# The MLP of a hybrid decoder layer as seven products of half matrices in two token groups

## The chip, the core and the metric

The kernel runs on one core of a Trainium2 chip. The core has five engines with instruction queues of their own: PE (TensorE, the matmuls), ACT (ScalarE), DVE (VectorE), POOL (GpSimd) and SP (SyncE, which mainly issues DMAs); PEld is PE's loading of weights. They meet through semaphores. Matmul results land in PSUM, 8 banks of 512 fp32 columns; everything else stands in SBUF, 128 partitions wide. The metric is device time in microseconds (us).

## What is computed

The reference is one inference step of a decoder layer for 1024 prompt tokens and 64 sample tokens (8 sequences of 8), model width 1024, hidden width 4096, in fp32. Cut to what matters here:

```python
def layer(x, c, lw, lb, s0, past):
    mod = (jax.nn.silu(c) @ lw['ada_w'] + lw['ada_b'])[:, None, :]
    sh1, sc1, gt1, sh2, sc2, gt2 = jnp.split(mod, N_MOD, axis=-1)
    h = rmsnorm(x, lw['n1_pre']) * (1.0 + sc1) + sh1
    y, new_state = token_mixer(h, lw, lb, s0, past)
    x = x + gt1 * rmsnorm(y, lw['n1_post'])
    h = rmsnorm(x, lw['n2_pre']) * (1.0 + sc2) + sh2
    u = jnp.square(jax.nn.relu(h @ lw['w_up'])) @ lw['w_down']
    x = x + gt2 * rmsnorm(u, lw['n2_post'])
    return x, new_state
```

The token mixer is the first part of the kernel; the MLP, the line with `w_up` and `w_down`, the second.

## The kernel before

Tokens lie along the columns, T = 1088 of them; channels lie along the partitions, 128 a tile, so KD = 8 tiles of the model width. Each fp32 operand of a large product is split in a high and a low part (ACT rounds the high part, DVE subtracts it from the value to have the low part), and the product is made of three matmuls: high by high, high by low, low by high.

The MLP goes over the hidden width in NMB = 8 blocks of MB = 512. A block has UT = 4 up units and 4 down units. An up unit is one tile of 128 hidden channels for all 1088 tokens: 8 input tiles × 3 split products × 3 pieces of columns (288, 512, 288), at L272, 72 matmuls. ACT takes the relu out of PSUM (L1140) and squares it to the high part `u_hi` (L1142); DVE squares the relu again (L1655) and subtracts the high part (L1658), which gives `u_lo`. A down unit (L2238) is two tiles of the model width from the 4 hidden tiles of the block: again 72 matmuls. ACT copies the result out (L1156) and POOL adds it to `yT` (L835), the sum over the blocks. Weights come in units of 512 KB through `w_raw`, two in turn, ACT makes the high part (`w_hi`, L254), DVE the low part (`w_lo`, L260), one unit ahead of PE. Blocks 1 to 6 are a hardware loop on every engine; block 7's down part is written out in pieces of 512, 256 and 320 columns (L2259), with DVE adding each piece to `yT` (L1672, L1677).

Before the MLP, the out projection (L2132) runs token tile by token tile. Each tile of 128 tokens is normalised, added to x (the sum is x1), normalised again and turned back to channels by PE (L2187 is the first up unit's pieces, run between these). x1 is kept in a scratch tensor in DRAM. At the end, `yT` is turned to tokens (PE, L2269), squared and summed (ACT, L1174), POOL makes the reciprocal root (L790, L792), DVE scales (L1684) and adds x1 (L1690; for two tiles POOL, L843), and SP stores the tile (L588).

The order on each engine is the order in which its program is written; nothing is rearranged later. An engine that waits holds all that stands behind it in its program.

## Time and profile before

| | |
|---|---|
| median of 3 runs | 2028.32 us (2026.79 to 2036.25) |
| span of the profiled execution | 2028.2 us |
| PE busy | 1907.2 us (94%), 12832 matmuls |
| DVE busy | 697.8 us (34%) |
| ACT busy | 599.7 us (30%) |
| POOL busy | 387.4 us (19%) |
| PE's share of the chain that ended last | 82%; L272 42%, L2238 17% |
| mean granted clock of PE | 0.985 |

Busy is time in which the engine ran at least one instruction; matmuls are pipelined, so a busy PE may still not be at its peak. The chain that ended last is found from the last instruction backwards, at each step to what released it. Instructions that follow each other on one engine can overlap at their ends: a duration is then longer than the step from one start to the next, and the step is what the engine is occupied. The granted clock is given as a share of 2.4 GHz; its two levels are 2.4 and 1.2 GHz.

### The profile page before, as it was taken

How to read it: one execution, taken by the hardware profiler on the slowest of the kernel's cores; microseconds unless marked ns; L12 is line 12 of the kernel's file. 1: busy time of each engine (PE TensorE's matmuls, PEld its weight loads, DVE VectorE, ACT ScalarE, POOL GpSimd, SP SyncE). 2: the span in 40 equal slices, each digit the busy share in tenths (PEclk: the TensorE clock that was granted, in tenths of full speed). 3: DMA queues.
4: the chain of work that ended last, by engine and by line, in shares of the span. 5: the costliest groups of instructions: out<-in, count | busy, mean ns of one | idle time of the engine just before them, and what ended most of it. 6: DMA issues, size and time to landing. Idle time of an engine off the chain costs nothing.

```text
span 2028.2 us, 32352 instructions
## 1 busy us (share of the span) xinstructions
PE 1907.2 (94%) x12832; PEld 1614.4 (80%) x12832; DVE 697.8 (34%) x907; ACT 599.7 (30%) x869; POOL 387.4 (19%) x427
## 2 busy tenths in 40 slices
PE   4988989789999999999999999999999999999987
PEld 2777867566898887777777778989899999999977
DVE  3634243444543552111113454222323132222235
ACT  5545444332332432011012232223222222222211
POOL 2222021232110112100000142303040303131202
PEclk9999999899999999999999999999999999999999
DMA  8111012287122023333231531211111111111132
GB/s 287 32 34 43 22 43 70 96 291 258 53 54 54 22 63 98 100 96 93 74 92 55 155 120 54 67 42 42 41 43 51 41 41 41 42 51 41 42 120 89
DMA packets 137685, 159.95 MB, mean 79 GB/s; under 512 B 10697, under 2 KB 111354, under 8 KB 136442
## 3 DMA queue, kind: packets, MB, share of 16 engines
q1 hardware_dynamic: 119568, 104.94, 16.8%
q0 software_dynamic: 15776, 46.68, 7.6%
q10 hardware_dynamic: 2250, 7.04, 1.0%
q8 instruction: 66, 1.08, 0.2%
q14 instruction: 25, 0.20, 0.0%
HBM read 142.72 MB, written 15.91 MB: 78 GB/s over the span
## 4 chain that ended last, share of the span: by engine, by line
PE 82%; DVE 4%; issue 3%; DMA 3%; ACT 3%; SPq 2%; POOL 1%; POOLq 1%; PEld 1%; ACTq 0%; DVEq 0%; PEldq 0%
PE psum L272 42%; PE psum L2238 17%; PE psum L2085 6%; PE psum L2132 4%; PE psum L1822 2%; PE psum L1835 1%; DMA work<-in_cache_k 1%; DVE nmax L1317 1%; ACT work L968 1%; PE psum L2187 1%; DMA work<-in_ada_w 1%; PE psum L1903 1%; SPq L452 1%; PE psum L2059 1%; PE psum L1897 1%
## 5 line engine op out<-in xcount | busy, mean ns | idle before, releaser
L272 PE MATMUL psum<-h_hi,w_hi 128*128 128x288 f32 (+1 forms) x1776 | 400.4, 334 | 3.9 <-DVE w_lo L260 2.9
L272 PE MATMUL psum<-h_hi,w_lo 128*128 128x288 f32 (+1 forms) x1776 | 394.0, 330 | 0.0
L272 PE MATMUL psum<-h_lo,w_hi 128*128 128x288 f32 (+1 forms) x1776 | 393.9, 330 | 0.0
L272 PEld LDWEIGHTS psum<-h_hi,w_hi 128*128 128x128 f32 x1776 | 269.3, 189 | 41.0 <-issue 10.1
L260 DVE TENSOR_TENSOR w_lo<-w_raw,w_hi 128x1024 fp32r<-128x1024 f32 x108 | 165.6, 1533 | 380.6 <-ACT w_hi L254 373.4
L272 PEld LDWEIGHTS psum<-h_lo,w_hi 128*128 128x128 f32 x1776 | 269.9, 188 | 28.4
L272 PEld LDWEIGHTS psum<-h_hi,w_lo 128*128 128x128 f32 x1776 | 269.8, 188 | 28.5
L835 POOL TENSOR_TENSOR work<-work 128x1088 f32<-128x1088 f32 x56 | 142.6, 2546 | 514.4 <-ACTq L1157 514.4
L2238 PE MATMUL psum<-u_hi,w_lo 128*128 128x288 f32 (+1 forms) x672 | 148.4, 328 | 0.0
L2238 PE MATMUL psum<-u_lo,w_hi 128*128 128x288 f32 (+1 forms) x672 | 148.4, 328 | 0.0
L2238 PE MATMUL psum<-u_hi,w_hi 128*128 128x288 f32 (+1 forms) x672 | 148.4, 328 | 0.0
L254 ACT ACTIVATE w_hi<-w_raw 128x1024 fp32r<-128x1024 f32 x108 | 113.7, 1053 | 79.0 <-DVEq L1553 68.8
L1156 ACT ACTIVATE work<-psum 128x1088 f32<-128x1088 f32 x56 | 60.5, 1080 | 234.5 <-PE psum L2238 234.5
L1655 DVE TENSOR_TENSOR work<-work 128x1088 f32<-128x1088 f32 x32 | 41.3, 1292 | 256.1 <-ACTq L1141 256.1
L2085 PE MATMUL psum<-mix,work 128*128 128x288 f32 (+1 forms) x384 | 121.2, 472 | 0.0
L1140 ACT ACTIVATE work<-psum 128x1088 f32<-128x1088 f32 x32 | 34.6, 1081 | 282.0 <-PE psum L272 273.8
L2238 PEld LDWEIGHTS psum<-u_hi,w_hi 128*128 128x128 f32 x672 | 101.8, 188 | 10.3
L2238 PEld LDWEIGHTS psum<-u_hi,w_lo 128*128 128x128 f32 x672 | 101.8, 188 | 10.2
L2238 PEld LDWEIGHTS psum<-u_lo,w_hi 128*128 128x128 f32 x672 | 101.7, 188 | 10.2
L2085 PEld LDWEIGHTS psum<-mix,work 128*128 128x128 f32 x384 | 71.6, 190 | 45.4 <-issue 33.6
L1550 DVE TENSOR_TENSOR work<-psum,work 128x1088 f32<-128x1088 f32 (+1 forms) x16 | 20.7, 1292 | 175.9 <-PE psum L2085 175.9
L1060 ACT ACTIVATE work<-psum 128x1088 f32<-128x1088 f32 x16 | 17.2, 1077 | 202.2 <-PE psum L272 202.2
(367 smaller groups left out, 2338.4 us busy)
## 6 DMA issues: line engine op xcount, KB each, us to landing
w_raw<-in_w_in SPq DMA_DIRECT2D x44, 512.0 KB, 3.9
work<-in_cache_k SPq DMA_DIRECT2D x64, 256.0 KB, 5.9
work<-in_cache_v POOLq DMA_DIRECT2D x64, 256.0 KB, 4.9
work<-in_ada_w POOLq DMA_DIRECT2D x32, 512.0 KB, 4.1
w_raw<-in_w_mlp_up SPq DMA_DIRECT2D x32, 512.0 KB, 4.0
w_raw<-in_w_mlp_down SPq DMA_DIRECT2D x32, 512.0 KB, 3.4
work<-in_ada_w SPq DMA_DIRECT2D x8, 1024.0 KB, 16.0
out<-work POOLq DMA_DIRECT2D x12, 512.0 KB, 4.2
```

The costliest lines, as they stand in the source:

```text
L254: nc.scalar.activation(w_hi[:, slot, :] if home is None else home, w_raw[:, slot, :], ACT.Copy)\
L260: nc.vector.tensor_sub(low, w_raw[:, slot, :], high.bitcast(F32)).then_inc(w_lo_ready, 1)
L272: last = nc.tensor.matmul(out[:, a:b], w, m[:, k, a:b], start=(k == 0 and w is wh and m is h_hi), stop=(k == KD - 1 and w is wl))
L835: nc.gpsimd.tensor_add(yT[:, j, :], yT[:, j, :], down[j % 2]).then_inc(down_free, 1)
L1140: ACTIVATE(relu[j % 2], acc((U_MLP + j) % 2), ACT.Relu).then_inc(acc_read, 1)
L1156: ACTIVATE(down[i], acc((U_MLP + i) % 2), ACT.Copy).then_inc(acc_read, 1)
L1550: v.tensor_mul(out, acc(j if first and dd == 0 else 1), gate).then_inc(br_read, 1)
L1655: v.tensor_mul(usq, relu[j % 2], relu[j % 2])
L1822: last = mm(bank(6, 0, P)[rows, :], f_vtok[:, kb, rows], probsT[j][:, kb, :], start=(kb == 0), stop=(kb == i))
L2085: last = mm(acc(j if first_pair and dd == 0 else 1)[:, a:b], w_br[:, 4 * j + k, :], mix[:, (G, 0)[j] + k, a:b], start=(k == 0), stop=(k == 3))
L2132: last = mm(psum[0:token_rows(s), y_out(s) + a:y_out(s) + a + 512], m[:, k, tok], w[:, a:a + 512], start=(k == 0 and m is h_hi and w is ou ...
L2238: product = mm(out[:, a:b], w, m[:, k, a:b], start=(k == 0 and w is wh and m is u_hi), stop=(k == UT - 1 and w is wl))
```

## The change

The MLP is rewritten. Tokens are taken in two groups g of 544 (512 prompt and 32 sample tokens), each in two halves of H = 272 columns. The hidden width is taken in NHB = 4 blocks b of 1024. The work is a list of NQ = 64 jobs. An up job ("U") makes two tiles of hidden channels for both halves of a group from all 8 input tiles; a down job ("D") makes two tiles of the model width for both halves from the 8 hidden tiles of a block. So each is a product of 2 × 2 cells, and it is computed by one level of Strassen's scheme in Winograd's form: seven products of cells and sums before and after, where the plain way has eight products. A product is 4 input tiles × 3 split products = 12 matmuls of 272 columns: 64 × 7 × 12 = 5376 matmuls.

Per job, the sums and parts that are needed are these.

- DVE, for the next job: four sums of weights (`weight_sum`, 128x512). For products five ahead: ACT the high part (`weight_high`, 128x512), DVE the low part (`weight_low`), seven each, into a ring of RING = 5.
- ACT copies the first product out of PSUM (`copy_out`), DVE adds the other six in seven additions of 128x272 (`output`); the last is followed by a drain. A down job of b > 0 then adds its four cells to `yT` (128x1088).
- After an up job, ACT does relu and square (`square`, 128x1088 each), DVE four sums of hidden cells (`combine`, 128x272), ACT high parts of 816 and 1088 columns (`up_high`), DVE the low parts of both (`up_low`). This is done in the job that follows; for the first up job of a block b > 0, which stands before the down jobs of block b - 1, the high and low parts come five jobs later. After the last up job of a group (`ends_up`) all of it is done at once, at the end of that job.
- PE has six banks in turn; a product waits for the bank of the product six before it. Product 1 of a job is read a second time by the second addition of step 5, so the next job's product 0 waits for that addition.

The weights pass twice, once for each group: 2 transfers of 512 KB per job, into two buffers in turn. The normalised input of the second group goes through a scratch tensor in DRAM and comes back during jobs 29 and 30. The sums of input cells are made by POOL for the first group, with its low parts shared by POOL and DVE, and by DVE for the second (jobs 29 to 32). x1 is stored straight into the outputs; the finished tiles (five in a group) are added to them by DMAs that POOL issues (`fin_store`). The first group's tiles are finished in jobs 32 to 34. POOL no longer adds down results. Outside the MLP, some semaphores are merged, the merged activations are split in two pieces, and the sample tile comes fifth in the token order.

```diff
--- before.py
+++ after.py
+        RING = 5
...
+        NQ = 16 * NHB
...
+        def job_list():
+            for g in range(2):
+                yield "U", g, 0, 0
+                for b in range(NHB):
+                    for p in range(1, 4):
+                        yield "U", g, b, p
+                    if b < NHB - 1:
+                        yield "U", g, b + 1, 0
+                    for p in range(4):
+                        yield "D", g, b, p
...
+        def finished_in(q):
+            for x in (q - 1, q - 5):
+                if x >= 0 and JOBS[x][0] == "U":
+                    _, g, b, p = JOBS[x]
+                    late = 5 if (p == 0 and b > 0) else 1
+                    if late == q - x and not (b == NHB - 1 and p == 3):
+                        return JOBS[x]
+            return None
...
+        def ends_up(q):
+            return JOBS[q][0] == "U" and JOBS[q][2:] == (NHB - 1, 3)
...
+            def load_weights(q):
+                kind, g, b, p = JOBS[q]
+                if q >= 2:
+                    sp.wait_ge(mw_lo, 7 * (q - 1))
+                for half in (1, 0):
+                    if kind == "U":
+                        at = P * (8 * b + 4 * half + p)
+                        src = w_up_v[:, :, at:at + P]
+                    else:
+                        at = P * (4 * half + p)
+                        src = w_dn_v[:, 8 * b:8 * b + 8, at:at + P]
+                    sp.dma_start(mw_raw[q % 2][:, half, :, :], src).then_inc(mw_landed[q % 2], 16)
...
+            def fin_store(g, f):
+                pool.wait_ge(fin_scaled, NF * g + f + 1)
+                dst = yp_v[:, 4 * g + f, :] if f < 4 else ys_v[2 * HS * g:2 * HS * (g + 1), :]
+                pool.dma_start(dst, fin_tok[g][f], accum_op=ALU.add).then_inc(fin_stored, 16)
...
+            def weight_high(n):
+                q, i = n // 7, n % 7
+                if i in (0, 3, 6):
+                    act.wait_ge(mw_landed[q % 2], 32 * (q // 2 + 1))
+                else:
+                    act.wait_ge(mw_summed, 4 * q + {1: 1, 2: 2, 4: 3, 5: 4}[i])
+                if n >= RING:
+                    act.wait_ge(prod_done, n - RING + 1)
+                ACTIVATE(ring_hi[n % RING], weight_of(n), ACT.Copy).then_inc(mw_hi, 1)
...
+            def copy_out(q):
+                act.wait_ge(prod_done, 7 * q + 1)
+                if q >= 2:
+                    act.wait_ge(dve_read, 8 * (q - 2) + 8)
+                    if JOBS[q - 2][0] == "U":
+                        act.wait_ge(u_squared, ups_by(q - 2))
+                ACTIVATE(job_copy[q % 2][:, C11, :], job_bank(7 * q), ACT.Copy).then_inc(act_cp, 1)
...
+            def square(q):
+                _, g, b, p = JOBS[q]
+                e = up_count(g, b, p)
+                act.wait_ge(dve_read, 8 * q + 8)
+                act.wait_ge(u_split, 2 * e)
+                ACTIVATE(u_new[:, 0:4, :], job_copy[q % 2], ACT.Relu)
+                act.drain()
+                ACTIVATE(u_new[:, 0:4, :], u_new[:, 0:4, :], ACT.Square).then_inc(u_squared, 1)
...
+                    if i == 0:
+                        copy_out(q)
+                        if q and JOBS[q - 1][0] == "U" and not ends_up(q - 1):
+                            square(q - 1)
...
+                    if i in (2, 4) and finished_in(q):
+                        up_high(finished_in(q), i == 4)
...
+                    if i == 6 and ends_up(q):
+                        square(q)
+                        up_high(JOBS[q], False)
+                        up_high(JOBS[q], True)
+                    if n + RING < 7 * NQ:
+                        weight_high(n + RING)
...
+            def weight_sum(q, j):
+                raw = mw_raw[q % 2]
+                dve.wait_ge(mw_landed[q % 2], 32 * (q // 2 + 1))
+                if j in (1, 3):
+                    dve.wait_ge(mw_summed, 4 * q + j // 2 + 1)
+                a, b, op = ((raw[:, 1, 0:4, :], raw[:, 1, 4:8, :], ALU.add), (w_sum[0], raw[:, 0, 0:4, :], ALU.subtract),
+                            (raw[:, 0, 0:4, :], raw[:, 1, 0:4, :], ALU.subtract),
+                            (raw[:, 0, 4:8, :], w_sum[1], ALU.subtract))[j]
+                v.tensor_tensor(w_sum[j], a, b, op).then_inc(mw_summed, 1)
+            def weight_low(n):
+                dve.wait_ge(mw_hi, n + 1)
+                v.tensor_sub(ring_lo[n % RING], weight_of(n), ring_hi[n % RING].bitcast(F32)).then_inc(mw_lo, 1)
...
+            def up_low(job, top):
+                _, g, b, p = job
+                e = up_count(g, b, p)
+                if top:
+                    dve.wait_ge(u_high, 2 * e + 2)
+                    v.tensor_sub(ut_l[p], u_new[:, 4:8, :], ut_h[p].bitcast(F32)).then_inc(u_split, 1)
+                else:
+                    dve.wait_ge(u_high, 2 * e + 1)
+                    v.tensor_sub(ub_l[p], u_new[:, 1:4, :], ub_h[p].bitcast(F32)).then_inc(u_split, 1)
...
+            def combine(job, part):
+                _, g, b, p = job
+                e = up_count(g, b, p)
+                dve.wait_ge(u_squared, e + 1)
+                if part >= 2:
+                    dve.wait_ge(u_combined, 4 * e + (1, 3)[part - 2])
+                dst, x, y = ((4, 0, 1), (5, 2, 0), (6, 2, 4), (7, 3, 6))[part]
+                v.tensor_sub(u_new[:, dst, :], u_new[:, x, :], u_new[:, y, :]).then_inc(u_combined, 1)
+            def output(q, i):
+                kind, g, b, p = JOBS[q]
+                n, cells, u2 = 7 * q, job_copy[q % 2], job_u2[q % 2]
+                out = yT[:, p, :, :] if kind == "D" and b == 0 else cells
+                dve.wait_ge(prod_done, n + i + 1)
+                if i == 2:
+                    dve.wait_ge(act_cp, q + 1)
+                    if g and kind == "D" and b == 0 and p == 0:
+                        dve.wait_ge(y_ready, NT + 1 + NF)
+                    v.tensor_add(u2, cells[:, C11, :], job_bank(n + 2)).then_inc(dve_read, 1)
+                if i == 3:
+                    v.tensor_add(out[:, C11, :], cells[:, C11, :], job_bank(n + 3)).then_inc(dve_read, 1)
+                    dve.wait_ge(dve_read, 8 * q + 1)
+                    v.tensor_add(cells[:, C12, :], u2, job_bank(n + 1)).then_inc(dve_read, 1)
+                if i == 4:
+                    v.tensor_add(cells[:, C21, :], u2, job_bank(n + 4)).then_inc(dve_read, 1)
+                if i == 5:
+                    dve.wait_ge(dve_read, 8 * q + 3)
+                    v.tensor_add(out[:, C12, :], cells[:, C12, :], job_bank(n + 5)).then_inc(dve_read, 1)
+                    dve.wait_ge(dve_read, 8 * q + 4)
+                    v.tensor_add(out[:, C22, :], cells[:, C21, :], job_bank(n + 1)).then_inc(dve_read, 1)
+                if i == 6:
+                    v.tensor_add(out[:, C21, :], cells[:, C21, :], job_bank(n + 6)).then_inc(dve_read, 1)
+                    dve.drain().then_inc(dve_read, 1)
+                    if kind == "D" and b:
+                        v.tensor_add(yT[:, p, :, :], yT[:, p, :, :], cells).then_inc(y_added, 1)
+                    elif kind == "D":
+                        dve.sem_inc(y_added, 1)
...
+                    if i in (0, 1, 3, 4) and q + 1 < NQ:
+                        weight_sum(q + 1, (0, 1, None, 2, 3)[i])
+                    if i >= 2:
+                        output(q, i)
+                    if i in (2, 3) and q and JOBS[q - 1][0] == "U" and not ends_up(q - 1):
+                        combine(JOBS[q - 1], 2 * i - 4)
+                        combine(JOBS[q - 1], 2 * i - 3)
+                    if i in (3, 5) and finished_in(q):
+                        up_low(finished_in(q), i == 5)
...
+                    if i == 6 and ends_up(q):
+                        for part in range(4):
+                            combine(JOBS[q], part)
+                        up_low(JOBS[q], False)
+                        up_low(JOBS[q], True)
+                    if n + RING < 7 * NQ:
+                        weight_low(n + RING)
...
+            def job_product(q, i):
+                job, n = JOBS[q], 7 * q + i
+                kind, g, b, p = job
+                out = job_bank(n)
+                pe.wait_ge(mw_lo, n + 1)
+                if n >= 6:
+                    old, o = (n - 6) // 7, (n - 6) % 7
+                    if o == 0:
+                        pe.wait_ge(act_cp, old + 1)
+                    else:
+                        pe.wait_ge(dve_read, 8 * old + (None, 6, 1, 2, 4, 5, 7)[o])
+                if kind == "U" and b == 0 and p == 0:
+                    if g:
+                        pe.wait_ge(hp_dve, 5 + i + 1)
+                    elif i in (3, 5):
+                        pe.wait_ge(hp_pool, {3: 1, 5: 2}[i])
+                    else:
+                        pe.wait_ge(hp_dve, {0: 1, 1: 2, 2: 3, 4: 4, 6: 5}[i])
+                if kind == "D" and p == 0 and i < 2:
+                    pe.wait_ge(u_split, 2 * up_count(g, b, 4) - 1 + i)
+                for k in range(4):
+                    for w, low in ((ring_hi, False), (ring_hi, True), (ring_lo, False)):
+                        last = mm(out, w[n % RING][:, k, :], moving(job, i, k, low),
+                                  start=(k == 0 and w is ring_hi and not low),
+                                  stop=(k == 3 and w is ring_lo))
+                last.then_inc(prod_done, 1)
```

The diff leaves out the removed functions, which are printed above. What stands on the engines at the start of a job: first DVE before, at the end of the loop and the start of block 7 (`relu_ready` and `w_hi_ready` are given by ACT, L1666 is the loop's branch):

```order
L260 TENSOR_TENSOR w_lo<-w_raw,w_hi 128x1024 [waits w_hi_ready]
L1666 REGISTER_ALU
L1666 COMPARE_AND_BRANCH
L260 TENSOR_TENSOR w_lo<-w_raw,w_hi 128x1024 [waits w_hi_ready]
L1655 TENSOR_TENSOR work<-work 128x1088 [waits relu_ready]
L1658 TENSOR_TENSOR u_lo<-work,u_hi 128x1088 [waits u_hi_ready]
```

DVE after, from the start of a job that follows an up job (L1855 is a sum of weights, L1859 a weight low part, L1910 to L1923 are output additions, L1899 the combinations, L1889 and L1886 the low parts of hidden cells; a region is a stretch of SBUF):

```order
L1855 TENSOR_TENSOR region4<-region2 128x512 [waits mw_landed0]
L1859 TENSOR_TENSOR region_r6<-region6,region_r6 128x512 [waits mw_hi]
L1855 TENSOR_TENSOR region4<-region4,region2 128x512 [waits mw_summed,mw_landed0]
L1859 TENSOR_TENSOR region_r1<-region2,region_r1 128x512 [waits mw_hi]
L1910 TENSOR_TENSOR region1<-region4,psum 128x272 [waits act_cp,prod_done]
L1899 TENSOR_TENSOR region4<-region4 128x272 [waits u_squared] x2
L1859 TENSOR_TENSOR region_r1<-region2,region_r1 128x512 [waits mw_hi]
L1855 TENSOR_TENSOR region0<-region2 128x512 [waits mw_landed0]
L1912 TENSOR_TENSOR region4<-region4,psum 128x272 [waits prod_done]
L1914 TENSOR_TENSOR region4<-region1,psum 128x272 [waits dve_read]
L1899 TENSOR_TENSOR region4<-region4 128x272 [waits u_combined,u_squared] x2
L1889 TENSOR_TENSOR region_r3<-region4,region_r2 128x816 [waits u_high]
```

Where three instructions stood for a unit, there are now a dozen and more in three of a job's seven steps, weights, output additions and combinations in turns. A down job that follows a down job, on DVE after, from its third step:

```order
L1910 TENSOR_TENSOR region1<-region4,psum 128x272 [waits act_cp,prod_done]
L1859 TENSOR_TENSOR region_r2<-region2,region_r2 128x512 [waits mw_hi]
L1855 TENSOR_TENSOR region0<-region2 128x512 [waits mw_landed1]
L1912 TENSOR_TENSOR region4<-region4,psum 128x272 [waits prod_done]
L1914 TENSOR_TENSOR region4<-region1,psum 128x272 [waits dve_read]
L1859 TENSOR_TENSOR region_r6<-region4,region_r6 128x512 [waits mw_hi]
L1855 TENSOR_TENSOR region6<-region2,region4 128x512 [waits mw_summed,mw_landed1]
L1916 TENSOR_TENSOR region4<-region1,psum 128x272 [waits prod_done]
L1859 TENSOR_TENSOR region_r6<-region4,region_r6 128x512 [waits mw_hi]
```

It has no combinations and no low parts of hidden cells. ACT before, at the same place (L1160 is the loop's branch):

```order
L1156 ACTIVATE work<-psum 128x1088 [waits down_free]
L1160 REGISTER_ALU
L1160 COMPARE_AND_BRANCH
L254 ACTIVATE w_hi<-w_raw 128x1024 [waits unit_done,raw_landed0]
L1140 ACTIVATE work<-psum 128x1088 [waits unit_done]
L1142 ACTIVATE u_hi<-work 128x1088
```

ACT after, at the place of the DVE piece above (L1346 copies out the first product, L1354 and L1356 are relu and square, L1278 makes a weight high part, L1338 the high part of three hidden cells):

```order
L1278 ACTIVATE region_r2<-region2 128x512 [waits prod_done,mw_landed0]
L1278 ACTIVATE region_r6<-region0 128x512 [waits prod_done,mw_summed]
L1346 ACTIVATE region4<-psum 128x272 [waits dve_read,prod_done]
L1354 ACTIVATE region4<-region4 128x1088 [waits u_split,dve_read]
L1356 ACTIVATE region4<-region4 128x1088
L1278 ACTIVATE region_r6<-region6 128x512 [waits prod_done,mw_summed]
L1278 ACTIVATE region_r1<-region2 128x512 [waits prod_done,mw_landed0]
L1338 ACTIVATE region_r5<-region4 128x816 [waits u_squared,prod_done]
```

Before, the weight high part of the next unit (L254) stands ahead of relu and square; now the two stand between the copy of the job's first product and the high part for the product five ahead, whose low part is the second instruction in DVE's piece.

## Rows read from the trace of the kernel before

**Rows 1.** The chain that ended last, of before: start us, us, what.

```profile
1218.98 3.16 PE psum L2187 x24
...
1417.59 48.64 PE psum L272 x288
1466.23 47.99 PE psum L2238 x288
...
1900.72 48.65 PE psum L272 x288
```

**Rows 2.** Busy time by stretch: us, engines busy (x instructions), PEclk, DMA share, GB/s.

```profile
1417.60:1514.20 96.60, 96.60 (x578) 87.36 (x578) 24.66 (x16) 25.48 (x24) 20.38 (x8) 1.00 0.14 44
1969.00:1975.40 6.40, 5.67 (x13) 4.46 (x14) 2.01 (x5) 0.00 (x0) 0.00 (x0) 0.50 0.01 3
2012.20:2028.20 16.00, 3.06 (x24) 2.56 (x24) 9.10 (x7) 3.34 (x6) 7.79 (x9) 0.74 0.35 127
```

**Rows 3.** Waits, 1247 to 1950 us: total us, times, longest us.

```profile
ACT work L1140 <- PE psum L272: 273.8, 30, 12.0
DVE w_lo L260 <- ACT w_hi L254: 266.9, 28, 9.9
```

**Rows 4.** Timeline of PE, last down stage: start us, us of the run, engine, line.

```profile
1984.04 0.28 PE L2259 MATMUL psum<-u_lo,w_hi 128*128 128x256 f32 x1
1984.16 0.28 PE L2259 MATMUL psum<-u_hi,w_lo 128*128 128x256 f32 x1
```

**Rows 5.** Timeline of DVE, three places, xcount a run of equal instructions.

```profile
1113.10 6.09 DVE L1530 TENSOR_TENSOR h_lo<-work,h_hi 128x1088 fp32r<-128x1088 f32 x5
...
1243.11 1.29 DVE L1655 TENSOR_TENSOR work<-work 128x1088 f32<-128x1088 f32 x1 [8.16 <-ACTq L1141]
1244.48 1.29 DVE L1658 TENSOR_TENSOR u_lo<-work,u_hi 128x1088 fp32r<-128x1088 f32 x1
1245.90 1.22 DVE L260 TENSOR_TENSOR w_lo<-w_raw,w_hi 128x1024 fp32r<-128x1024 f32 x1
...
1969.00 1.87 DVE L1672 TENSOR_TENSOR work<-work,psum 128x512 f32<-128x512 f32 x3
```

**Rows 6.** DVE instructions by line and shape, 1219 to 2028.2 us: xcount | busy us, mean ns.

```profile
L260 DVE TENSOR_TENSOR w_lo<-w_raw,w_hi 128x1024 fp32r<-128x1024 f32 x61 | 108.2, 1773 | 272.5 <-ACT w_hi L254 266.9 <-issue 4.6
...
L1672 DVE TENSOR_TENSOR work<-work,psum 128x512 f32<-128x512 f32 x8 | 5.3, 683 | 9.7 <-PE psum L2259 9.7
...
L1677 DVE TENSOR_TENSOR work<-work,psum 128x256 f32<-128x256 f32 x8 | 3.4, 422 | 5.3 <-PE psum L2259 5.1
```

**Rows 7.** ACT: three instructions of the timeline, then two groups by line and shape.

```profile
1241.87 1.08 ACT L1140 ACTIVATE work<-psum 128x1088 f32<-128x1088 f32 x1 [8.18 <-PE psum L2187]
1243.06 1.11 ACT L1142 ACTIVATE u_hi<-work 128x1088 fp32r<-128x1088 f32 x1
1244.08 1.04 ACT L254 ACTIVATE w_hi<-w_raw 128x1024 fp32r<-128x1024 f32 x1
...
L979 ACT ACTIVATE work<-psum 128x512 f32<-128x512 f32 x16 | 9.6, 598 | 15.1 <-PE psum L1835 14.5 <-issue 0.6
...
L979 ACT ACTIVATE work<-psum 128x256 f32<-128x256 f32 x16 | 6.2, 384 | 4.0 <-PE psum L1835 2.7 <-issue 1.2
```

**Rows 8.** POOL instructions by line and shape, 1219 to 2028.2 us.

```profile
L835 POOL TENSOR_TENSOR work<-work 128x1088 f32<-128x1088 f32 x56 | 142.6, 2546 | 514.4 <-ACTq L1157 514.4
```

**Rows 9.** DMA issues of the page: xcount, KB each, median us from issue to landing.

```profile
w_raw<-in_w_mlp_up SPq DMA_DIRECT2D x32, 512.0 KB, 4.0
w_raw<-in_w_mlp_down SPq DMA_DIRECT2D x32, 512.0 KB, 3.4
...
out<-work POOLq DMA_DIRECT2D x12, 512.0 KB, 4.2
```

**Rows 10.** Timeline of the tail, all engines: a square, the root on POOL, a scaling.

```profile
2013.51 1.02 ACT L1174 ACTIVATE work<-psum 128x1024 bf16<-128x1024 f32 x1 [2.32 <-PE psum L2269]
...
2015.10 0.57 POOL L792 TENSOR_TENSOR stat<-stat,half 128x1 f32<-128x1 f32 x1
...
2015.71 1.28 DVE L1684 SCALAR_TENSOR_TENSOR work<-psum,stat,work 128x1024 f32<-128x1024 f32 x1 [2.15 <-POOL stat L792]
```

**Rows 11.** Timeline of PE after a pause; in brackets the idle time before.

```profile
1969.73 0.80 PE L2259 MATMUL psum<-u_hi,h_lo 128*128 128x512 f32 x1 [4.15 <-DVE work L1672]
1970.32 0.63 PE L2259 MATMUL psum<-u_lo,h_lo 128*128 128x512 f32 x1
1970.75 1.05 PE L2259 MATMUL psum<-u_hi,h_lo 128*128 128x512 f32 x2
```

785 lines of the change are left out of this document (412 added, 373 removed).

## The prediction

> **What bounds the kernel now.** I read the chain of waits first, since it names what sets the end. Through the MLP it holds TensorE alone: an up stage of 48.64 us, a down stage of 47.99 us, so 96.6 us for one block of 512 hidden channels, and this pattern stands eight times between 1218.98 and the last block [rows 1]. The busy time by stretch says the same: in the 96.60 us of one block PE is busy 96.60 us at a granted clock of 1.00, DVE 24.66, ACT 25.48, POOL 20.38 [rows 2]. Then the waits: DVE stood 266.9 us on ACT's high parts and ACT 273.8 us on PE's accumulators [rows 3]. So the MLP is bound by PE, and DVE has some 72 us free in each block. The change buys PE columns with DVE work, and the question is whether DVE's 72 us are enough.
>
> The profiled execution has a span of 2028.2 us; the median of the runs shown is 2028.32, so a sum made against the span needs no correction.
>
> **PE.** Each job is seven products of 4 × 3 matmuls of 272 columns where eight would be the plain way. In the last down stage matmuls of 256 columns start 0.12 us apart [rows 4]; 24 matmuls of 288 columns take 3.16 us, 0.132 each [rows 1]. 272 lies halfway: 0.126 us. A product is 1.51 us, a job 10.6 us, 64 jobs 678 us, against 8 × 96.6 = 773 us before. PE alone would give back 95 us.
>
> **DVE, the price of it.** What an instruction occupies is read from starts, not from durations: three additions of 128x512 with a PSUM source take 1.87 us in all while one lasts 0.683, so they start 0.595 us apart; five of 128x1088 take 6.09 us while one lasts 1.29, so 1.20 us apart [rows 5, 6]. The line through both is 1.05 ns a column: 272 columns 0.34 us, 816 columns 0.91 us. A drain in between lengthens the step from 1.20 to 1.37 us [rows 5], so 0.2 us each. Per job DVE now does 4 weight sums and 7 weight low parts of 512 (11 × 0.595 = 6.55), 7 output additions of 272 (2.40) and a drain: **9.2 us**. After an up job come 4 combinations of 272 and a drain (1.6) and the two low parts of 816 and 1088 columns (2.1): 3.7 us. A down job of the later three hidden blocks adds 1.20 for the sum into yT. So jobs that carry an up job's rest take 12.9 us of DVE against 10.6 of PE; plain down jobs 10.4 against 10.6. With 64 jobs, 32 ups and 24 such sums, DVE has 589 + 118 + 29 = 736 us of work, against 678 of PE. **DVE becomes the bound**, and more than half of PE's 95 us goes to it. What speaks for cheaper DVE work: before, a low part of 1024 columns took 1.77 us on the mean because POOL's additions (2.55 us each) ran beside it, where 1.22 is what it takes alone [rows 5, 6, 8]; these POOL additions are gone in the new jobs. I have used undisturbed rows, so nothing more is to be gained from that.
>
> The Trainium skill, "VectorE: DVE Perf Modes", section "The DRAIN you can't avoid", says that the next Vector instruction does not start before the pipeline has emptied. The 1.87 us for three [rows 5] speak against it: by whole durations they would be 2.05. By that rule each instruction would cost some 0.09 us more; it is rival E below.
>
> **ACT, a wait that the change adds.** In the step that opens a job, ACT's order is: copy out of the first product, then (after an up job) relu and square of 1088 columns, and only then the high part that DVE's second instruction of the job needs; the last order fence of the change shows it. Count from T, the end of the second addition of step 5, because that addition frees the bank for the next job's first product. DVE goes on with the 1088 low part (1.20), a weight low part (0.60), the last output addition and its drain (0.54), a low part and a weight sum (1.20): at T + 3.54 it needs the high part. ACT: the first product ends at T + 1.6, its copy at T + 2.05 (0.42 for 272 columns, from 0.384 for 256 [rows 7]); relu may start with the drain at T + 2.34 and takes 1.19 to the next start; square 1.02; the high part of 512 columns 0.60 [rows 7] and a handover: T + 5.2. **DVE waits 1.65 us**, and everything behind it on DVE, low parts and output additions, waits too; PE waits for those. That stands in each job after an up job, 15 in each token group: 30 × 1.65 = 50 us. Its bounds: nothing, if relu overlaps more than I think, and 2.5 us each (75 us) where there is no 1088 low part in front of it.
>
> **Sum of a group.** Hidden blocks 1 and 2: 11.3 (the first up, no rest of an up but late low parts) + 3 × 14.55 + 13.7 (the first down, combinations without low parts) + 3 × 10.6 = 100.5 us each: longer than the 96.6 of before for the same work. Block 0 without its first up, where all four ups carry a rest: 4 × 14.55 + 12.5 + 31.8 = 102.5. Block 3: 11.3 + 2 × 14.55 + 31.8 + 17.5, since the last up's square, combinations, high and low parts are done in line and the first down waits some 7 us for them: 89.7. A group 393.2, both 786.4.
> - The first up of group 0 starts while the last tokens are normalised and POOL makes its input sums (1088 columns at 2.55 us each [rows 8], in a chain): between 10.6 and 25 us, I take 17. The first up of group 1: 10.6.
> - Group 1's input sums and low parts, 4 × 1.4 + 7 × 1.2 us on DVE: 13. Group 0's five finished tiles on DVE, 1.28 us each [rows 10] with drains, in jobs that are bound by DVE: 8.
> - Sum: 835 us from 1218.98, where the MLP's work begins to mix with the end of the out projection [rows 1]: 2054.
> - The tail: last sum into yT 1.8; transposes; five squares on ACT in a row of 1.2; 1.0 of POOL; scaling 1.28 [rows 10]; five DMAs issued by POOL one after another, and 4.2 to land [rows 9]: 20 us, where before 16.0 us followed the last product [rows 2]. The accumulating form of the DMA stands in no row; 2 to 10 us. 2074.
> - Clock: after 4.15 us of idle time PE restarted at a granted clock of 0.50 [rows 2, 11]. In the jobs after an up PE now idles 14.55 − 10.6 = 4 us. I take 4 us in all for it, since PE is not the bound there. **2078 us.**
>
> Weights are now loaded twice, two transfers of 512 KB per job, issued about 9 us before they are needed. One takes 3.4 to 4.0 us [rows 9]; cover ends if both together take over 9 us. I cost it at nothing; if the cover goes, each job loses the excess. The removed reload of x1 and POOL's additions lay beside PE and give nothing back. The merged semaphores cost nothing: they stand outside the MLP.
>
> **Rivals.**
> - **A, PE stays the bound (faster).** If DVE's occupancy of a 512 column instruction were under 0.39 us, a job with an up's rest would fit in 10.6 us. Then 1219 + 17 + 63 × 10.6 + 14 + 20 = about 1938. Against it: the 0.595 of [rows 5]. For it: only that no row shows these weight tiles as sources. 0.07.
> - **B, DVE bound, no wait on ACT.** The sum without the 50 us and the 4 of the clock: 2024, and 2008 if the small waits go too (736 of DVE work, 8 of start, 25 of pieces and tiles, 20 of tail). That is 'no change' in the main. It decides at ACT reaching the high part by T + 3.54. 0.20.
> - **C, the forecast**, 2045 to 2095: from a wait of 0.8 us in each of the 30 jobs to one of 2.2. 0.50.
> - **D, as C with PE at half clock after each pause.** The row after a pause of 4.15 us has 512 column matmuls 0.43 us apart, twice the full clock's [rows 11]. Then the first product takes 3.0 us in place of 1.5, its copy ends at T + 3.55, and ACT's chain 1.2 us later: 30 × 1.2 = 36 us more, 2110; up to 2135 if the third product, for which DVE waits too, is late as well. It decides at pauses of the length of that row. 0.15. The Trainium skill, "TensorE: Matmul & The Clock Gate", section "HAM oscillation — how this bites in real kernels", tells that a pause in every tile re-throttles every tile, which is this case; the trace shows the one pause and its 0.50.
> - **E, whole durations on DVE.** 1,350 instructions × 0.09 = 120 us, 2195. It decides at DVE's starts being 0.68 us apart for 512 columns. 0.03.
> - That the change doesn't do what it says (weights late in every job, 1 to 2 us × 64): 2140 to 2200. 0.05.
>
> **How the numbers follow.** The forecast is C's 2078. The range leaves out A, E, late weights, the upper quarter of D and the very end of B: 2010 to 2125. About 0.5% (10 us) is what a measurement can tell from no change. Faster than 2018: A and a fifth of B, 0.11. Within: most of B, 0.15. Slower: 0.74.
>
> **What would show it.** In the profile after: DVE busy near 90% of the MLP, PE busy 80 to 88% there; the chain of waits with DVE lines in place of PE; a wait of DVE's weight low part on ACT's weight high part some 30 times with about 1.6 us each; 512 column subtractions 0.6 us apart; jobs after an up of 14.5 us and plain down jobs of 10.6; the granted clock under 1.00 in the jobs after an up if D holds. PE busy near 99% in the MLP would make A right and my reading of the DVE rows wrong.

## The result and the profile after

The changed kernel takes 2139.14 us (median of 4 runs, 2136.89 to 2143.18) against 2029.46: 1.0526 times the time before, 95% interval 1.0498 to 1.0554. Slower was forecast, but by 2.5%, and 2139 lies above the range of 2010 to 2125. The profiled execution has a span of 2141.6 us; against the forecast of 2078 that is 63.6 us too long.

First the page of after, its span, its busy times and the chain that ended last by engine:

```profile
span 2141.6 us, 36101 instructions
PE 1881.7 (88%) x13608; PEld 1656.4 (77%) x13608; DVE 1247.3 (58%) x2132; ACT 833.3 (39%) x1351; POOL 261.6 (12%) x392
PE 47%; issue 25%; DVE 15%; ACT 3%; POOLq 2%; DMA 2%; DVEq 2%; POOL 1%; ACTq 1%; SPq 1%; PEld 1%; PEldq 0%
```

PE has 25 us less to do than before, DVE 550 us more. PE's share of the chain fell from 82% to 47%. The chain holds one "issue" piece of 376 us, in which POOL stood at a wait for the last sum into yT; it followed POOL there and says nothing of the MLP. So the waits of after must be read by themselves, here from 1250 to 2100 us: engine and line, what it waited for, us in total, times, longest us.

```profile
ACT region_r L1278 <- PE psum L2492: 182.5, 212, 6.4
ACT region L1346 <- PE psum L2492: 150.3, 62, 8.5
PEld psum L2492 <- DVE region_r L1859: 105.2, 39, 7.4
PE psum L2492 <- DVE region L1921: 93.3, 36, 7.2
DVE region_r L1859 <- ACT region_r L1278: 79.1, 67, 3.0
```

Before, DVE and ACT waited for PE [rows 3]; now PE waits for DVE, for weight low parts (L1859) and for the second addition of step 5 (L1921), which frees a bank. And DVE waits for ACT's weight high part. The busy time of one hidden block (block 1 of group 0: four up jobs, four down jobs), with the columns of [rows 2], beside the 96.60 us that a block of the same work took before:

```profile
1369.12:1474.45 105.33, 92.27 (x675) 91.32 (x674) 92.49 (x172) 51.48 (x81) 0.00 (x0) 0.92 0.30 80
```

DVE 92.49 us busy where it had 24.66, PE 92.27 where it had 96.60, and a granted clock of 0.92 where it had 1.00.

Every job has one addition that frees the next job's first bank (L1921). The prediction's T is its end; the table goes by its start, 0.43 us earlier, and the time from one to the next is the job's length. From the trace, in us, with the forecast beside it (U 3 is the up job with p = 3 of a block, D 0 the down job with p = 0; the two D 0 of the last block are those of group 0 and of group 1, and the first of them stands in the row below it too):

| job | forecast | after |
|---|---|---|
| U 1 of a block (D before it) | 11.3 | 11.45 to 11.49 |
| U 2 | 14.55 | 14.59 to 14.61 |
| U 3, U 0 of the next block | 14.55 | 15.77 to 15.89 in most |
| D 0 | 13.7; in block 0 12.5 | 13.8 to 14.5; in block 0 13.7, 14.3 |
| D 1 | 10.6 | 10.5, or 12.0 |
| D 2, D 3 | 10.6 | 10.51 to 10.57 |
| D 0 of the last block | 17.5 | 19.05, 19.57 |
| from the start of group 0's last D 0 to U 2 of group 1 | 110.0 | 110.6 |
| from 1219 to the end of the out projection | nothing | 14.2 |
| from there to the first T | 17 | 29.5 |
| all jobs from the first T to the last | 822 | 846.3 |
| from the last T to the end | 20 | 32.6 |

The 63.6 us are in four places: 14.2 ahead of the MLP, 12.5 at its start, 24.3 in the jobs, 12.6 in the tail. The first of them needs a word. The forecast counts from 1218.98, where the out projection of before ends; in after it ends at 1233.19. The out projection itself is not longer, nor is what stands ahead of it from PE's transposition of `mod_cols` on (816.50 us in before, 830.60 in after). Here both stretches, before and then after, columns as in [rows 2]:

```profile
816.50:1218.98 402.48, 401.04 (x2294) 311.35 (x2293) 110.05 (x96) 72.89 (x92) 64.32 (x78) 1.00 0.33 97
1110.45:1218.98 108.53, 107.35 (x490) 84.28 (x491) 58.92 (x48) 35.64 (x50) 36.93 (x40) 1.00 0.42 129
```

```profile
830.60:1233.19 402.59, 400.69 (x2294) 311.33 (x2293) 112.37 (x102) 73.99 (x103) 70.30 (x80) 1.00 0.33 98
1124.50:1233.19 108.69, 107.05 (x490) 84.25 (x491) 61.03 (x51) 36.76 (x56) 42.91 (x42) 1.00 0.44 135
```

So the 14 us are there before 830.60 already. The eleven kernels of this study that have the change are alike in that part, and in their traces they reach this point anywhere from 818.4 (e5) to 834.4 us (e1); the one trace of before reaches it at 816.5. What sets it, and whether the change has a share in it, is not shown. Below, what an edit of the MLP does is therefore read from the end of the out projection on, and not from times of the whole kernel alone.

The mechanism in the jobs is the forecast one, as the next fences show: DVE, then ACT, at the start of U 3 of block 1, which carries the rest of U 2 (columns as in [rows 5]).

```profile
1395.21 0.43 DVE L1921 TENSOR_TENSOR region<-region,psum 128x272 f32<-128x272 f32 x1
1395.56 1.29 DVE L1886 TENSOR_TENSOR region_r<-region,region_r 128x1088 fp32r<-128x1088 f32 x1
1396.76 0.69 DVE L1859 TENSOR_TENSOR region_r<-region,region_r 128x512 fp32r<-128x512 f32 x1
1397.37 0.43 DVE L1923 TENSOR_TENSOR region<-region,psum 128x272 f32<-128x272 f32 x1
1397.94 0.69 DVE L1859 TENSOR_TENSOR region_r<-region,region_r 128x512 fp32r<-128x512 f32 x1
1398.55 0.68 DVE L1855 TENSOR_TENSOR region<-region 128x512 f32<-128x512 f32 x1
1402.02 0.69 DVE L1859 TENSOR_TENSOR region_r<-region,region_r 128x512 fp32r<-128x512 f32 x1 [2.78 <-ACT region_r L1278]
```

```profile
1398.89 0.40 ACT L1346 ACTIVATE region<-psum 128x272 f32<-128x272 f32 x1 [4.25 <-PE psum L2492]
1399.18 1.10 ACT L1354 ACTIVATE region<-region 128x1088 f32<-128x1088 f32 x1
1400.35 1.11 ACT L1356 ACTIVATE region<-region 128x1088 f32<-128x1088 f32 x1
1401.37 1.14 ACT L1278 ACTIVATE region_r<-region 128x512 fp32r<-128x512 f32 x2
```

T, the end of the first row, is 1395.64. DVE has nothing left to do at 1399.15, T + 3.51 (forecast T + 3.54); the high part that it needs comes after relu (L1354) and square (L1356), at 1402, so that DVE waits 2.78 us. The steps from start to start are the ones that the prediction used: 512 columns 0.60 us, 272 columns 0.34, 1088 columns 1.20. What its sum did not have is in ACT's first row: the copy starts at T + 3.25, where the sum had T + 1.6. PE tells why, with the 84 matmuls of U 3 and then of U 0 (in brackets the idle time before the run), and with the stretch in which U 3's first product runs (columns as in [rows 2]):

```profile
1395.79 13.09 PE L2492 MATMUL psum<-region_r 128*128 128x272 f32 x84 [3.80 <-DVE region L1921]
1411.68 12.08 PE L2492 MATMUL psum<-region_r 128*128 128x272 f32 x84 [2.80 <-DVE region L1921]
```

```profile
1395.79:1398.65 2.86, 2.86 (x13) 2.86 (x13) 2.72 (x5) 0.00 (x0) 0.00 (x0) 0.50 0.00 0
```

Seven products take 10.6 us at full clock; after pauses of 3.80 and 2.80 us these take 13.09 and 12.08, and the first of U 3's takes 2.86 us at a granted clock of 0.50, not 1.51. U 2, before which PE pauses 0.6 us only, has no such product, and DVE's wait there is 1.50 us, where the prediction summed 1.65:

```profile
1386.13 0.69 DVE L1859 TENSOR_TENSOR region_r<-region,region_r 128x512 fp32r<-128x512 f32 x1 [1.50 <-ACT region_r L1278]
```

### The profile page after: what moved, and what is told of

The parts are those of the page before. It is cut to its first block, busy times and chain, and to the rows that moved or that the text cites. A ratio compares the mean times of both kernels' runs of the same rounds, so it can differ in the third digit from the quotient of the medians.

```text
span 2141.6 us, 36101 instructions
## 1 busy us (share of the span) xinstructions
PE 1881.7 (88%) x13608; PEld 1656.4 (77%) x13608; DVE 1247.3 (58%) x2132; ACT 833.3 (39%) x1351; POOL 261.6 (12%) x392
## 4 chain that ended last, share of the span: by engine, by line
PE 47%; issue 25%; DVE 15%; ACT 3%; POOLq 2%; DMA 2%; DVEq 2%; POOL 1%; ACTq 1%; SPq 1%; PEld 1%; PEldq 0%
PE psum L284 23%; PE psum L2366 6%; PE psum L2492 5%; DVE region_r L1859 4%; DVE region L1855 2%; PE psum L2104 2%; PE psum L2412 2%; PE psum L2117 1%; DVE nmax L1546 1%; ACT work L1108 1%; DVEq L1924 1%; POOLq L924 1%; DMA work<-in_cache_k 1%; PE psum L2185 1%; PE psum L2340 1%
## 5 line engine op out<-in xcount | busy, mean ns | idle before, releaser
L2492 PE MATMUL psum<-region_r 128*128 128x272 f32 x5376 | 738.7, 302 | 127.9 <-DVE region L1921 93.3
L2492 PEld LDWEIGHTS psum<-region_r 128*128 128x128 f32 x5376 | 728.5, 201 | 136.6 <-DVE region_r L1859 105.2
L1859 DVE TENSOR_TENSOR region_r<-region,region_r 128x512 fp32r<-128x512 f32 x448 | 310.4, 693 | 85.2 <-ACT region_r L1278 79.7
L1278 ACT ACTIVATE region_r<-region 128x512 fp32r<-128x512 f32 x448 | 271.6, 625 | 191.9 <-PE psum L2492 183.2
L284 PE MATMUL psum<-h_hi,w_hi 128*128 128x288 f32 (+1 forms) x1056 | 239.1, 335 | 1.8 <-issue 1.1
L284 PE MATMUL psum<-h_hi,w_lo 128*128 128x288 f32 (+1 forms) x1056 | 233.0, 329 | 0.0
L284 PE MATMUL psum<-h_lo,w_hi 128*128 128x288 f32 (+1 forms) x1056 | 233.0, 329 | 0.0
L1855 DVE TENSOR_TENSOR region<-region 128x512 f32<-128x512 f32 x256 | 179.9, 703 | 0.5 <-issue 0.2
L284 PEld LDWEIGHTS psum<-h_hi,w_hi 128*128 128x128 f32 x1056 | 159.3, 188 | 26.2 <-issue 10.1
L284 PEld LDWEIGHTS psum<-h_hi,w_lo 128*128 128x128 f32 x1056 | 160.0, 188 | 15.9
L1346 ACT ACTIVATE region<-psum 128x272 f32<-128x272 f32 x64 | 25.5, 398 | 151.1 <-PE psum L2492 151.1
```

Source lines behind the costliest of these rows:

```text
L284: last = nc.tensor.matmul(out[:, a:b], w, m[:, k, a:b], start=(k == 0 and w is wh and m is h_hi), stop=(k == KD - 1 and w is wl))
L1278: ACTIVATE(ring_hi[n % RING], weight_of(n), ACT.Copy).then_inc(mw_hi, 1)
L1855: v.tensor_tensor(w_sum[j], a, b, op).then_inc(mw_summed, 1)
L1859: v.tensor_sub(ring_lo[n % RING], weight_of(n), ring_hi[n % RING].bitcast(F32)).then_inc(mw_lo, 1)
L2492: last = mm(out, w[n % RING][:, k, :], moving(job, i, k, low), start=(k == 0 and w is ring_hi and not low), stop=(k == 3 and w is ring_lo))
```

## The experiments

The theory: in jobs that carry an up job's rest DVE is the bound, lengthened by a wait on ACT; PE's pauses in them lower its clock, which starts ACT's chain later; the start is long because DVE and POOL stretch each other's instructions; the tail because POOL takes turns between roots and stores. The rival for all of it: PE's shorter products gain nothing, or weights come late, and DVE's waits are only cover.

### Does PE gain anything: e8_pe_alone

```diff
-                v.tensor_sub(ring_lo[n % RING], weight_of(n), ring_hi[n % RING].bitcast(F32)).then_inc(mw_lo, 1)
...
-                        last = mm(out, w[n % RING][:, k, :], moving(job, i, k, low),
+                        last = mm(out, ring_hi[n % RING][:, k, :], moving(job, i, k, low),
```

> All of DVE's work on weights is left out: no weight sums, no weight low parts; PE multiplies the high part in the place of the low one, so that its matmuls, columns and order stay. What is left on DVE is 6.3 us in a job after an up, 2.6 to 3.8 in a down job. Theory (PE's own part of the change is worth 773 - 678 = 95 us, and DVE eats it): every job but those at the change of groups takes 10.6 us at a granted clock of 0.97 or more, and the time is 1950 to 1985. Rival (7/8 of the columns in short matmuls is no gain on PE, by banks, weights or DMA): jobs over 11.5 us and 2020 or more.

Measured: 1972.72 us against 2027.08 before on the same chip. All jobs take 10.51 to 10.59 us but for the first two (12.5 and 10.7), those around the change of groups and the last block's D 0 (19.1 and 19.4). Its busy times by stretch, columns as in [rows 2]:

```profile
1400.00:1500.00 100.00, 100.00 (x798) 100.00 (x797) 47.74 (x96) 58.68 (x92) 0.00 (x0) 1.00 0.38 104
```

So the forecast 10.6 us for seven products is right, and the products are worth what their columns say, if nothing has to be made for them. The weights, loaded twice, come in time at this faster pace too. The rival falls.

### How much of it is DVE's work: e4_no_weight_sums

```diff
-                    if i in (0, 1, 3, 4) and q + 1 < NQ:
-                        weight_sum(q + 1, (0, 1, None, 2, 3)[i])
```

> The four weight sums of each job are left out (the products take the unsummed weights, so 4 x 64 instructions of DVE fall away); PE, ACT and the DMAs do what they did. Theory (DVE is the bound in the jobs after an up, PE in plain down jobs): the jobs after an up lose 1.8 to 2.4 us each and then some by the clock, those of 11.5 us fall to 10.6, the plain down jobs stay at 10.5; 2139 to between 2050 and 2075. Rival (PE and its clock, or ACT, bind): at most 20 us.

Measured: 2049.85 us, 89 us less. Jobs after an up took mostly 12.8 to 13.5 us, U 1 10.7, plain down jobs 10.5. Taking away 2.4 us of DVE work in a job took 1.7 to 3.1 us from the jobs after an up, 0.8 from U 1 and nothing from the down jobs, where PE is the bound. All jobs together took 766.3 us, 80 less than in after; most of what else its time shows (10.7 us) stands ahead of the end of the out projection, which the edit doesn't touch. DVE's wait on ACT did not go: 121.0 us in 134 waits, since DVE now arrives earlier at the same high part. In jobs of 12.8 us DVE has 10.5 us to do; that the rest is ACT's order is for the next runs to show.

### ACT's order: e1_square_later and e9_act_order_2

```diff
                     if i == 0:
                         copy_out(q)
-                        if q and JOBS[q - 1][0] == "U" and not ends_up(q - 1):
-                            square(q - 1)
...
                     if n + RING < 7 * NQ:
                         weight_high(n + RING)
+                    if i == 0 and squares:
+                        relu(q - 1)
+                    if i == 1 and squares:
+                        square_of_relu()
```

> Only ACT's order is changed: the weight high part of a job's first step now stands ahead of the relu, that of the second step between relu and square. Theory (DVE is the bound, and it waits on ACT's high part behind relu and square): of the 79 us that DVE stood on L1278 at most 25 stay, the jobs after an up job fall from 14.6 and 15.9 us to 13.0 to 14.0, plain down jobs stay at 10.5, and the time falls from 2139 to between 2070 and 2090. Rival (DVE's waits are cover for something else, such as PE's half clock or weights that come late): the waits move to another line and the time stays within 10 us of 2139.

Measured: 2108.84 us, less of a gain than the 49 to 69 us expected; the jobs together took 808.4 us, 37.9 less: the jobs after an up went to 13.8 us (14.7 to 14.9 in some), DVE's wait on L1278's product from 79.1 to 39.9 us. The trace of this run shows DVE at the third step of a job waiting 0.7 us for the next weight high part, which on ACT now stood behind the high part of 816 columns of hidden cells. The wait had moved to the next work of the up job in front of a weight high part. So in e9 the weight high part was put ahead there too:

```diff
-                    if i in (2, 4) and finished_in(q):
-                        up_high(finished_in(q), i == 4)
...
                     if i == 1 and squares:
                         square_of_relu()
+                    if i in (2, 4) and finished_in(q):
+                        up_high(finished_in(q), i == 4)
```

> As e1_square_later, and in the third and fifth step of a job ACT makes the weight high part before the high part of hidden cells, not after it. Nothing else is changed. Theory (what was left of DVE's wait, 40 us, had only moved from the square to the next work of up jobs that stands in front of a weight high part on ACT): of the 40 us at most 12 stay, the jobs after an up fall from 13.8 to 12.9 to 13.2 us, which is DVE's own work, and the time from 2109 to between 2082 and 2096. Rival (the rest is PE's first product at half clock): the jobs stay at 13.7 to 13.9 and the time within 5 us of 2109.

Measured: 2089.05 us (2084.82 and 2093.28), 1.0289 times before (1.0246 to 1.0331). Most jobs after an up take 13.00 to 13.03 us; of the six U 0 that follow a U 3, five take 14.3, behind a first product at half clock. The wait and the busy times by stretch:

```profile
DVE region_r L1865 <- ACT region_r L1278: 22.7, 48, 1.8
```

```profile
1450.00:1550.00 100.00, 91.62 (x710) 90.67 (x709) 97.41 (x181) 54.05 (x84) 0.00 (x0) 0.98 0.31 85
```

13.0 us is DVE's own work as the prediction summed it (9.2 + 3.7 = 12.9), and DVE is busy 97.41 of 100 us; no rearrangement on ACT can take away the 12.9. The jobs together take 787.4 us, 58.9 less than in after (50 by the medians of the whole kernels). That is not ACT's wait alone. In U 2, which the clock leaves alone, a job went from 14.60 to 13.01 us, and these 1.6 us are what the prediction put down for the wait (1.65). In U 3 it went from 15.89 to 13.01, of which some 1.3 us are the slow first product (e7 below), gone here as well: PE's pause before it fell from 3.80 to 2.21 us. The pause's length alone does not decide it. U 3 and the U 0 behind it, each after 2.2 us, by the stretches of their first products (columns as in [rows 2]):

```profile
1482.57:1485.40 2.83, 2.83 (x22) 2.83 (x23) 2.69 (x5) 1.04 (x3) 0.00 (x0) 1.00 0.03 6
1495.57:1498.40 2.83, 2.83 (x12) 2.83 (x13) 2.69 (x5) 0.00 (x0) 0.00 (x0) 0.50 0.00 0
```

The expected "at most 12 us of wait" was too low: 22.7 are left, 5.3 of it in U 0, 4.3 at the change of groups, 4.2 in U 1, and the rest mostly in down jobs, where PE is the bound anyway.

### PE's clock: e3_pe_kept_warm and e7_warm_where_idle

```diff
+                    if i == 0 and q >= 4 and q not in range(32, 36) and JOBS[q - 1][0] == "U" and not ends_up(q - 1):
+                        for _ in range(20):
+                            tr(bank(7, 0, P), ident[:, :], ident[:, :])
```

> In the jobs after an up job (but for the first few and those around the first group's finish) PE makes 20 idle transposes of a constant, about 2.6 us, into a spare bank before the job's first product, so that it does not stand still for 3 to 4 us. Nothing else changes. Theory (after such a pause PE runs the first product at half clock, 2.85 us instead of 1.5, and ACT's chain and DVE start that much later): the granted clock in the MLP goes from 0.93 to 0.97 or more, the 15.9 us jobs fall to 14.6, those of 14.6 stay, and the time falls by 15 to 25 us to between 2114 and 2124. Rival (the first product is slow for another reason, its operands or banks): the jobs stay at 15.9 or grow, and the time is 2135 or more.

Measured: 2142.39 us, nothing gained, and yet not the rival: U 3 and U 0 fell from 15.88 to 14.60, and U 2 rose from 14.60 to 15.89. Before U 2 PE pauses 0.6 us only, so that the 2.35 us of filler stood in the way of its first product and cost what the clock had cost elsewhere. The filler was then kept to jobs with two ups before them:

```diff
+                            and [JOBS[q - 1][0], JOBS[q - 2][0]] == ["U", "U"]:
```

> As e3_pe_kept_warm, but the 20 idle transposes stand only where the two jobs before are up jobs; the second up job of a block, before which PE pauses about 1 us only, is left alone. Theory (half clock after the pause makes 15.9 us of 14.6): the 15.9 us jobs fall to 14.6, the second up jobs stay at 14.6, together 13 to 17 x 1.3 us: 2118 to 2124. Rival (the filler cannot win because the delayed first product and the slow one cost the same): within 4 us of 2139.

Measured: 2131.01 us, less of a gain than expected: the stretch from the first T to the last fell from 846.3 to 837.8. PE in U 3 and U 0 of block 1 in e7, which answer to the two rows of after above:

```profile
1390.14 10.78 PE L2492 MATMUL psum<-region_r 128*128 128x272 f32 x84 [1.62 <-DVE region L1921]
1400.76 2.34 PE L2522 MATMUL psum<-ident 128*128 128x128 f32 x20
1404.73 10.80 PE L2492 MATMUL psum<-region_r 128*128 128x272 f32 x84 [1.63 <-DVE region L1921]
...
1433.01 37.18 PE L2492 MATMUL psum<-region_r 128*128 128x272 f32 x282 [2.96 <-DVE region L1921]
```

With the pause cut to 1.6 us the seven products run through in 10.8 us where they had 13.09 and 12.08, and eleven of the twelve filled U 3 and U 0 are 14.59 or 14.60 us long: the forecast without the clock, 14.55. (The twelfth, U 0 behind block 0 of group 1, is 15.90; there 3.1 us of pause are left behind the filler.) D 0, filled too, has 13.68, the forecast 13.7, in block 0 too, where 12.5 was forecast: there the clock is not what makes the difference. The clock's price then shows one job later: before D 1, which has no filler, PE pauses 2.96 us (the last row), and D 1 took 12.02 to 12.04 us in five of six blocks, where after had that in two; in the sixth the pause was 2.97 and nothing ran slow. That is part of why 13 jobs × 1.3 us did not become 17 us; the last block's D 0, over 20 us here, is another.

### The start: e5_pieces_on_dve

```diff
-            first_pieces(T3, hp_raw[B22], b12_raw)
-            first_pieces(T2, hp_raw[B22], hp_raw[T1])
...
-            low_piece(B21)
-            low_piece(B22)
...
+            first_sum(T3, hp_raw[B22], b12_raw)
+            first_sum(T2, hp_raw[B22], hp_raw[T1])
...
+                        piece_low(0, B21)
```

What was to be explained, from after: busy times from 1219 on and, of that, from the end of the out projection on (columns as in [rows 2]), then instructions of DVE from its timeline.

```profile
1219.00:1262.60 43.60, 30.72 (x158) 26.92 (x156) 39.86 (x36) 20.62 (x30) 25.06 (x15) 0.88 0.37 109
1233.19:1262.65 29.46, 16.53 (x92) 15.30 (x91) 26.30 (x27) 15.21 (x22) 15.05 (x8) 0.83 0.45 125
```

```profile
1219.82 7.03 DVE L1855 TENSOR_TENSOR region<-region 128x512 f32<-128x512 f32 x4 [0.19 <-issue]
...
1234.39 3.42 DVE L1866 TENSOR_TENSOR region_r<-region,region_r 128x1088 fp32r<-128x1088 f32 x1 [0.19 <-ACT region_r L1286]
...
1242.74 3.62 DVE L1866 TENSOR_TENSOR region_r<-region,region_r 128x1088 fp32r<-128x1088 f32 x1
```

DVE is busy 39.86 of 43.60 us, and 26.30 of the last 29.46. Four weight sums take 7.03 us where four steps of 0.60 are 2.5, and low parts 3.4 and 3.6 where 1.3 is usual; POOL has instructions of 2.4 to 3.3 us running beside them.

> The first group's four input sums and the low parts of two of its pieces are made by DVE in place of POOL; nothing else changes. Theory (at the start DVE is the bound, 39.9 of 43.6 us busy, and its instructions are stretched by POOL's beside them: four weight sums 7.03 us in place of 2.5, two low parts 3.4 and 3.6 in place of 1.3): the six added instructions, 7.6 us, cost less than the stretching and the waits for POOL's chain, so the second addition of step 5 of the first job comes at 1250 to 1258 in place of 1262.6, and the time falls by 4 to 12 us. Rival (DVE is simply full there, and POOL's share was help): it comes 5 to 8 us later, 2144 to 2148.

Measured: 2127.00 us; the first T at 1248.06 in place of 1262.65, inside what was expected. But the out projection ended at 1221.03 here and not at 1233.19: 12.2 of these 14.6 us stand ahead of it, in the part that the edit leaves as it was. From there to the first T, beside the 29.46 us of after:

```profile
1221.03:1248.06 27.03, 15.44 (x92) 14.38 (x92) 26.27 (x31) 15.32 (x22) 7.08 (x5) 0.82 0.41 118
```

The edit's own gain is 2.4 us; that the time met the expectation is luck. The seven kernels with this start as it was, e1 to e3, e6, e7, e9 and after, all have 29.46 or 29.47 us here, e10 with the new one 26.98, so the 2.4 us are clear of noise. The direction is the theory's, and the rival, 5 to 8 us later, falls: DVE's busy time in the stretch stayed (26.30, 26.27) with more instructions in it (27, 31). In e5 the four weight sums take 4.88 us and not 7.03, and two low parts of 1088 columns 2.49 together, where single ones took 3.42 and 3.62. So what POOL did beside DVE had stretched DVE's instructions by about as much as it took off it; in after PE waited besides for POOL's chain (5.8 us for the last low part). DVE remains full, 26.27 of 27.03. In e8, which leaves out all of DVE's work on weights, the same stretch takes 21.3 us.

### The tail: e2_roots_first and e6_plain_stores

The tail of after on POOL (L907 and L909 are the two parts of a root, with a drain between them; L982 issues a store):

```profile
2117.06 0.95 POOL L982 DMA_DIRECT2D out<-region  x1 [0.51 <-DVEq L1936]
2118.09 0.22 POOL L907 TENSOR_SCALAR stat<-stat 128x1 f32<-128x1 f32 x1
2122.44 0.57 POOL L909 TENSOR_TENSOR stat<-stat,half 128x1 f32<-128x1 f32 x1 [4.13 <-issue]
2122.96 0.93 POOL L982 DMA_DIRECT2D out<-region  x1
2123.97 0.22 POOL L907 TENSOR_SCALAR stat<-stat 128x1 f32<-128x1 f32 x1
2128.53 0.57 POOL L909 TENSOR_TENSOR stat<-stat,half 128x1 f32<-128x1 f32 x1 [4.34 <-issue]
```

Three roots had 4.13, 4.34 and 4.32 us between their parts, each right behind a store; the two roots with no store ahead had 0.16. (This tail takes 32.6 us in after and 32.4 to 33.5 in the seven other kernels that have it.)

```diff
                 for f in range(NF):
                     fin_scale(g, f)
-                    if f:
+                    if f and g == 0:
                         fin_store(g, f - 1)
-                fin_store(g, NF - 1)
+                for f in range(0 if g else NF - 1, NF):
+                    fin_store(g, f)
```

> In the second group's tail POOL first makes all five roots and then issues the five accumulating stores, where it took turns before. Theory (POOL's drain inside a root waits until the store issued ahead of it has been written out by POOL, 4.2 us each, three times): the scalings on DVE follow each other at 1.2 to 1.5 us, the stores are issued about 1 us apart, and the last 33 us after the last output addition shrink by 9 to 13 us: 2126 to 2130. Rival (a store keeps POOL or the DMA queue busy for 5 to 6 us whatever stands between): the stores stay 6 us apart and the time stays within 3 us of 2139.

Measured: 2132.20 us; the tail went from 32.6 to 26.4 us, 6.2 less where 9 to 13 were expected. The gaps in the roots went, and the five stores were issued together:

```profile
2115.70 4.43 POOL L982 DMA_DIRECT2D out<-region  x5 [0.21 <-issue]
```

But they end 10.6 us after the last was issued. e6 leaves x1 out, as its expectation says, and stores without adding:

```diff
-                pool.dma_start(dst, fin_tok[g][f], accum_op=ALU.add).then_inc(fin_stored, 16)
+                pool.dma_start(dst, fin_tok[g][f]).then_inc(fin_stored, 16)
```

> As e2_roots_first, and the finished tiles overwrite the outputs in place of being added to them (x1 is left out of the result). Theory (the accumulating DMA moves 2.2 MB at some 205 GB/s in the tail, where plain stores before moved 400 GB/s; reading and adding halves the rate): the stretch from the last output addition to the end falls from 26.4 to 19 to 22 us. Rival (the queue that POOL writes is slow by itself, accumulating or not): it stays at 25 to 27 us.

Measured: 2128.23 us and a tail of 19.6 us. The DMA view of the tail, queue with its packets, MB and share of 16 engines, and the issues with their us to landing, first e2 (from 2104 us), then e6 (from 2100 us):

```profile
q0 software_dynamic: 624, 2.23, 45.7%
out<-region POOLq DMA_DIRECT2D x4, 512.0 KB, 9.3
```

```profile
q0 software_dynamic: 624, 2.23, 22.2%
out<-region POOLq DMA_DIRECT2D x4, 512.0 KB, 4.2
```

The same 2.23 MB in the same queue keep the DMA engines busy 45.7% of 26.7 us when they are added, 22.2% of 26.6 us when they are only written: 12.2 against 5.9 us. Adding took twice the engines' time, and in the tail it costs 6.8 us (26.4 to 19.6). The queue itself is not slow. Without both, the tail is the 20 us of the forecast.

### All repairs: e10_all_repairs

The edits of e2, e5 and e9 in one kernel.

> As e9_act_order_2, with the five roots before the stores (e2) and the first group's pieces on DVE (e5). Theory (the three causes lie in stretches that don't overlap, so their gains add): the time of e9 less 6 for the tail and 12 to 15 for the start, 2062 to 2078, still slower than before by 1.7 to 2.5%, since DVE's own work, 12.9 us against PE's 10.6 in a job after an up, is left. Rival (the gains overlap, as a start that comes earlier lengthens what follows): 2080 or more.

Measured: 2070.33 us (2066.66 to 2072.55, 4 runs), 1.0196 times before (1.0166 to 1.0226). First T at 1253.3, jobs 787.3 us, tail 27.0. Against e9's trace the span is 15.7 us shorter: 5.8 in the tail, 2.5 from the end of the out projection to the first T, where 12 to 15 had been expected, nothing in the jobs, and 7.3 ahead of that end, which no edit explains. So the gains of start and tail add to those of e9, but the expected time was met in part by luck. The kernel is still slower than before. A block like that of before's 96.6 us takes 95.5 in e10, though jobs after an up have 13.0 us of DVE work where PE has 10.6; what is left is at the change of groups, the start and the tail, and in the part ahead, which the kernel before did not have in this length.

## Why the prediction went wrong, step by step

- **PE's term was right.** 10.6 us a job, measured 10.51 to 10.59 in e8 and in the plain down jobs of after.
- **DVE's term was right.** 12.9 us, measured 13.0 once ACT and the clock were out of the way (U 2 and U 3 of e9); 11.3 for U 1, measured 11.5; DVE became the bound. Rival A (PE stays the bound) and rival E (whole durations) fall: 512 columns start 0.60 us apart.
- **ACT's wait was right in place and size.** 1.65 us and a job of 14.55 forecast, 1.50 and 14.60 in U 2, and 14.60 in e7's U 3 and U 0; the new order took 1.6 us from U 2 (e9). Rival B (no wait) falls. The mechanism behind it has one more link than the prediction told: other high parts of the up job stand before weight high parts in later steps, and take over the wait as soon as the square is moved (e1).
- **The clock's term was mis-sized: 4 us.** This is the step that failed in the jobs. The prediction reasoned that PE is not the bound there. But ACT's chain begins with the copy of the first product, which is then late by as much as that product is slow; rival D said just that, at 1.2 us a job, and it measured 1.3 in U 3 and U 0 and 1.5 in some D 1. U 2 was spared, as PE pauses 0.6 us before it. The middle is 28.3 us over the sum without the clock's 4. The fourteen U 3 and U 0 that carry a rest make 17.8 of it: 16.2 in thirteen with a slow product, and 1.6 in U 3 of group 1's block 0, which has none (16.20 us; 16.09 in e7), for a reason that no run shows. D 0 and D 1 make 7.2, of which 2.4 are not the clock's (D 0 of block 0, as e7 shows), and the last block's two D 0 3.6; the rest evens out. e7 gives back 8.5; that the remainder in D 1 is the clock as well is read from the half-speed products in the trace, and no run took it away alone. The Trainium skill's page "TensorE: Matmul & The Clock Gate", section "HAM oscillation — how this bites in real kernels", was named in the prediction as rival D's rule, that a pause in every tile re-throttles every tile. The trace agrees for U 3 and U 0 of after, where thirteen of fourteen have a product of 2.8 to 3 us in place of 1.5; for the shorter pauses of e9 it agrees in part, as U 3 and U 0 differ there.
- **The start was mis-sized: 17 us, measured 29.5, and 14.2 us ahead of it were put at nothing.** The sum begins at before's 1218.98, as if the part ahead of the MLP would end where it ended before; it ended at 1233.19, and why stays open. The start itself was bounded by 10.6 and 25 us, from POOL's chain and PE alone. DVE's own list there was never summed: four sums, seven weight low parts and five pieces, on top of the last tokens' normalisation. And the prediction said that nothing is to be gained or lost from POOL beside DVE, since POOL has nothing to do in the new jobs. That holds for the jobs and not for the start, where POOL is busy 15.05 of 29.46 us. The row for it stood in the section: a low part of 1.77 us on the mean with POOL beside it, 1.22 alone [rows 5, 6]. What the runs show of the 12.5 us: 2.4 go with POOL's share (e5), and 8.2 without DVE's work on weights (e8).
- **The tail was mis-sized: 20 us, measured 32.6.** The prediction named 2 to 10 us for the accumulating form of the DMA, but its 20 took none of it; at half the rate of a plain store the five cost 6.8 us (e6), inside that bound. The alternation of roots and stores, 6.2 us (e2), was not foreseen. With neither the tail is 19.6.
- **The range.** Its upper end, 2125, came from the clock alone. The three mis-sized terms and the part ahead all lay on one side. The part ahead alone would not have put the time outside the range, nor would any one of the terms; start, jobs and tail together are 49.4 us, and without the 14.2 the profiled span would be 2127, at the range's edge. In each of the three places a second engine or the DMA had a part that the sum left out.
- **A slip of the sum.** 4 × 1.4 + 7 × 1.2 us for group 1's input sums and low parts is 14, not 13; it changes nothing.
- **No effect, as forecast:** weights loaded twice (512 KB now land in 5.1 to 5.4 us in place of 3.4 to 4.0 [rows 9], and no wait on a DMA stands among the long waits of the jobs), and, with no run of their own, the dropped reload of x1, the merged semaphores.

What was not tried: to have weight sums and low parts made once for both groups, which would halve 6.6 of DVE's 9.2 us a job. e4 and e8 bound what that could bring.

## What to carry to other kernels

An algorithm that saves an eighth of the matmuls and pays with element-wise sums must be costed on the engine that makes the sums, at its start-to-start steps, job by job; here DVE's 12.9 us replaced PE's 10.6 in half of the jobs, while a sum over the whole MLP (736 against 678 us) hid how uneven that is. On an in-order engine look for the small piece that another engine needs at once and that stands behind a long one: putting the 0.6 us high parts before relu, square and hidden high parts gave back 58.9 us in the jobs without changing an instruction, part of it the clock's. Cost the start and the tail from the full list of every engine's work in them, and not as remainders. And read an edit's gain from the stretch that it changes: a part that it left alone moved the time by up to 16 us between these kernels' traces.

## What the runs showed that was not expected

- A drain on POOL behind a store that POOL issues takes 4.1 to 4.3 us with 512 KB stores, where it takes 0.16 us without one. Issuing the next store does not wait so: five were issued in 4.43 us.
- An accumulating DMA moves 2.23 MB in 12.2 us of the engines' time, a plain one in 5.9.
- Moving six instructions, 7.6 us, from POOL to a DVE that was 89% busy made the start 2.4 us shorter: from the end of the out projection to the first T 27.0 us in two kernels, against 29.5 in seven, with DVE busy 26.27 us (e5) and 26.22 (e10) against 26.30 (after).
- After pauses of 2.5 to 5.4 us before U 3 and U 0 of after, PE ran its first product, once its second, at half speed; with the pause cut to 1.6 us by idle transposes it did not. The length of the pause is not all of it: after 2.2 us the U 3 of e9 ran at full clock, and four of the five U 0 behind them at half.
